# A two-layer hybrid encoder step: the narrow gate columns are projected together with their neighbours

**Trace summary.** How to read it: one execution, slowest core, us unless ns; L and a number is a source line. 1 busy time by engine, 2 the same in 40 slices (tenths; PEclk the granted TensorE clock), 3 DMA queues, 4 the chain that set the end, 5 groups by cost and what they waited for, 6 DMA issues and landing times. The chain is left out here.

```text
span 4008.1 us, 46460 instructions
## 1 busy us (share of the span) xinstructions
PE 3775.2 (94%) x17509; PEld 2176.3 (54%) x17509; DVE 1690.1 (42%) x2925; ACT 1090.4 (27%) x2792; POOL 404.8 (10%) x553
## 2 busy tenths in 40 slices
PE   6899999999979999998999499999999989799998
PEld 3455555555445555655554355545444449666665
DVE  2121222222135555544444244243344347487784
ACT  0211111121124444432221222223132226322322
POOL 0000000000000000000000010000000002344442
PEclk9899999999969999997999699999999998799999
DMA  5611221221163100003322511111111128955652
GB/s 177 235 59 61 76 65 53 74 71 51 32 164 88 27 23 19 10 11 138 105 84 61 215 43 48 51 50 61 45 53 37 53 69 247 257 144 155 180 141 81
DMA packets 346001, 362.15 MB, mean 90 GB/s; under 512 B 128228, under 2 KB 270095, under 8 KB 343631
## 3 DMA queue, kind: packets, MB, share of 16 engines
q1 hardware_dynamic: 303814, 305.44, 25.4%
q10 hardware_dynamic: 35112, 30.37, 2.5%
q0 software_dynamic: 6880, 23.73, 2.0%
HBM read 231.45 MB, written 128.01 MB: 90 GB/s over the span
## 5 line engine op out<-in xcount | busy, mean ns | idle before, releaser
L517 PE MATMUL a_bank<-a_w_in,a_hT 128*128 128x512 f32 (+5 forms) x2176 | 780.1, 514 | 2.2 <-ACT a_hT L607 2.2
L1837 PE MATMUL d_bank<-d_hT,d_w_in 128*128 128x512 f32 (+1 forms) x1920 | 726.4, 535 | 8.2 <-DMA d_w_in<-in_c_w_in 4.7
L517 PEld LDWEIGHTS a_bank<-a_w_in,a_hT 128*128 128x128 f32 (+1 forms) x2176 | 383.7, 188 | 374.2 <-issue 324.8
L1837 PEld LDWEIGHTS d_bank<-d_hT,d_w_in 128*128 128x128 f32 x1920 | 338.2, 194 | 358.5 <-issue 353.6
L970 PE MATMUL c_ps<-c_kT,c_q 96*128 96x512 f32 (+5 forms) x688 | 302.5, 574 | 22.8 <-DMA c_kT<-scratch_kT 14.7
L1843 PE MATMUL d_bank<-d_w_in,d_hT 128*128 128x512 f32 (+3 forms) x816 | 272.8, 485 | 0.0
L2657 PE MATMUL r_bank<-k_w_next,r_mixT 128*128 128x512 f32 (+1 forms) x544 | 252.6, 614 | 2.1 <-ACT r_mixT L2715 2.1
L1969 DVE SCALAR_TENSOR_TENSOR d_cv<-d_xb,k_wconv,d_cv 128x512 f32<-128x512 f32 (+1 forms) x360 | 237.0, 658 | 12.8
L1411 PE MATMUL m_bank<-m_w_out,m_mixT 128*128 128x512 f32 (+1 forms) x544 | 237.6, 595 | 0.7 <-ACT m_mixT L1495 0.7
L1967 DVE TENSOR_SCALAR d_cv<-d_xb,k_wconv 128x512 f32<-128x512 f32 (+1 forms) x120 | 52.9, 441 | 406.3 <-ACT d_xb L1910 398.6
L1187 DVE TENSOR_REDUCE c_part<-c_ps 128x1 f32<-128x1024 f32 (+9 forms) x144 | 137.7, 960 | 178.2 <-PE c_ps L970 175.8
(11 more groups left out here) (364 smaller groups left out, 4406.1 us busy)
## 6 DMA issues: line engine op xcount, KB each, us to landing
k_n_kv<-scratch_qkv SPq DMA_DIRECT2D x17, 1024.0 KB, 5.0
scratch_qkv<-d_ts SPq DMA_DIRECT2D x64, 256.0 KB, 2.3
a_w_ada<-in_c_w_ada SPq DMA_DIRECT2D x16, 768.0 KB
d_w_in<-in_c_w_in ACTq DMA_DIRECT2D x6, 2048.0 KB, 21.1
l_kT<-scratch_g_kT SPq DMA_DIRECT2D x17, 512.0 KB, 5.2
l_qT<-scratch_g_qT SPq DMA_DIRECT2D x17, 512.0 KB, 5.8
k_n_kT<-scratch_g_kT SPq DMA_DIRECT2D x17, 512.0 KB, 5.7
r_qT<-scratch_g_qT SPq DMA_DIRECT2D x17, 512.0 KB, 7.7
```

What stands on the lines that cost most here:

```text
L517: mm = nc.tensor.matmul(o[:n, 0:w], hT[u][:, k, :n], w_in[:, k, c0:c0 + w], start=(k == 0), stop=(k == KD - 1))
L1837: mm = nc.tensor.matmul(o[:, 0:w.w], w_in[:, k, w.a * P:(w.a + 1) * P], hT[w.r % 2][:, k, 0:w.w], start=(k == 0), stop=(k == KD - 1))
```

**Old kernel.**

| | before |
|---|---|
| median of 3 runs | 4013.32 us |
| span of the profiled execution | 4008.1 us |
| TensorE (PE) busy | 3775.2 us, 94% |
| VectorE (DVE) busy | 1690.1 us, 42% |
| ScalarE (ACT) busy | 1090.4 us, 27% |
| `gif` matmuls (128x8), layer 0 | 256 instructions of full tiles |
| `ab` matmuls (128x16), layer 1 | 256 instructions of full tiles |
| `z` matmuls (128x512), layer 1 | 512 instructions of full tiles |

**Computes.**

```python
IN_A_SIZES = (384, 256, 32, 256, 256, 512, 4, 4, 512, 1024)   # layer 0, 3240 columns
IN_C_SIZES = (3072, 8, 8, 1024)                               # layer 1, 4112 columns

# layer 0
q_a, c_new, kr_new, mq, mk, mv, mi, mf, mo, z = split_cols(h @ w_in, IN_A_SIZES)
li = (mi + b_i)
lf = jax.nn.log_sigmoid(mf + b_f)
mixed = jnp.concatenate([o_mla, hm], axis=-1) * jax.nn.silu(z)

# layer 1
qkv, a, bb, z = split_cols(h @ w_in, IN_C_SIZES)
g = -jnp.exp(a_log) * jax.nn.softplus(a + dt_bias)
beta = jax.nn.sigmoid(bb)
return (o @ w_out) * ...                                      # o is gated by silu(z)
```

**Patch.** In layer 0 the 8 gate columns are placed right behind the latent columns in the weight buffer (the source in memory is as before, so they come with a load of their own), and the `ckr` projection is 296 instead of 288 columns wide; `gif` is no projection of its own any more, and VectorE adds the bias from the `ckr` bank before it copies that bank. In layer 1 the 16 columns `a`, `b` and the 1024 columns of `z` are one range of 1040 columns, cut into thirds of 352, 344 and 344; the first third carries `a` and `b`, which VectorE copies out. `tz` and `zo` are 352 wide.

```diff
-C_Q, C_KV, C_MQ, C_MV, C_G, C_MO, C_Z, W_A = 0, 384, 672, 1184, 1696, 1704, 2216, 3240
+C_Q, C_KV, C_G, C_MQ, C_MV, C_MO, C_Z, W_A = 0, 384, 672, 680, 1192, 1704, 2216, 3240
+D_MQ, D_G = 672, 1696
...
-        SLOTS = ["qa", "ckr", "mqk", "mv", "gif", "mo", "z0", "q0", "q1", "v", "kT", "z1", "qT0", "qT1", "ada"]
+        SLOTS = ["qa", "ckr", "mqk", "mv", "mo", "z0", "q0", "q1", "v", "kT", "z1", "qT0", "qT1", "ada"]
...
+                s0 = D_MQ if name == "mlstm" else c0
+                sp.dma_start(w_in[:, :, c0:c1], io["a_w_in"][:, s0:s0 + c1 - c0].rearrange("(k p) n -> p k n", p=P)).then_inc(part_in[name], 16)
+                if name == "latent":
+                    sp.dma_start(w_in[:, :, C_G:C_G + 8],
+                                 io["a_w_in"][:, D_G:D_G + 8].rearrange("(k p) n -> p k n", p=P)).then_inc(part_in[name], 16)
...
-                proj(t, u, "ckr", C_KV, KVL + DR)
+                proj(t, u, "ckr", C_KV, KVL + DR + 8)
...
-                proj(t, u, "gif", C_G, 8)
...
+                nc.vector.tensor_tensor(K["mif"][:n, bass.ds(t, 1), :].rearrange("p a g -> p (a g)"),
+                                        o[:n, KVL + DR:KVL + DR + 8], K["b_if"][:n, :], ALU.add)
                 nc.vector.tensor_copy(ckr[:n, :], o[:n, 0:KVL + DR]).then_inc(free, 1)
...
+        AB = 2 * GH
+        THIRDS = [(0, 352), (352, 696), (696, AB + D)]
...
-        tz = sb("tz", [P, 512])
-        zo = sb("zo", [P, 512])
+        tz = sb("tz", [P, 352])
+        zo = sb("zo", [P, 352])
...
-                rest += [Item("z", q, j, half) for j in range(len(ROUNDS[q])) for half in range(2)] + \
-                        [Item("ab", q, j) for j in range(len(ROUNDS[q]))]
+                rest += [Item("z", q, j, third) for j in range(len(ROUNDS[q])) for third in range(3)]
...
-                elif w.kind in ("z", "ab"):
-                    c0, width = (GC + 16 + w.b * 512, 512) if w.kind == "z" else (GC, 16)
+                elif w.kind == "z":
+                    c0, c1 = THIRDS[w.b]
                     for k in range(KD):
-                        mm = nc.tensor.matmul(o[:n, 0:width], hT[w.r % 2][:, k, w.a * P:w.a * P + n],
-                                              w_in[:, k, c0:c0 + width], start=(k == 0), stop=(k == KD - 1))
+                        mm = nc.tensor.matmul(o[:n, 0:c1 - c0], hT[w.r % 2][:, k, w.a * P:w.a * P + n],
+                                              w_in[:, k, GC + c0:GC + c1], start=(k == 0), stop=(k == KD - 1))
...
                 elif w.kind == "z":
+                    skip, _, m = gate_columns(w)
                     dve.wait_ge(z_tanh, w.k + 1)
-                    ch.link(nc.vector.tensor_scalar(tz[:n, :], tz[:n, :], 1.0, 0.5, ALU.add, ALU.mult))
+                    if w.b == 0:
+                        nc.vector.tensor_copy(K["abb"][:n, ROUNDS[w.r][w.a], :], bank[w.bank][:n, 0:AB])
+                    ch.link(nc.vector.tensor_scalar(tz[:n, 0:m], tz[:n, 0:m], 1.0, 0.5, ALU.add, ALU.mult))
                     if w.k >= 1:
                         dve.wait_ge(st_z, 16 * w.k)
-                    nc.vector.tensor_tensor(zo[:n, :], bank[w.bank][:n, :], tz[:n, :], ALU.mult).then_inc(freed[w.bank], 1)
-                elif w.kind == "ab":
-                    dve.wait_ge(filled[w.bank], w.held)
-                    t = ROUNDS[w.r][w.a]
-                    nc.vector.tensor_copy(K["abb"][:n, t, :], bank[w.bank][:n, 0:16]).then_inc(freed[w.bank], 1)
+                    nc.vector.tensor_tensor(zo[:n, 0:m], bank[w.bank][:n, skip:skip + m], tz[:n, 0:m],
+                                            ALU.mult).then_inc(freed[w.bank], 1)
```

More of the change, by code:

```diff
@@ L390, in project_a @@
         bank = [ctx.enter_context(nc.psum_tensor(f"a_bank{i}", [P, 512], F32)) for i in range(4)]
-        PARTS = {"latent": (C_Q, C_MQ), "mlstm": (C_MQ, C_MO), "gate0": (C_MO, C_Z + 512), "gate1": (C_Z + 512, W_A)}
+        PARTS = {"latent": (C_Q, C_G), "mlstm": (C_MQ, C_MO), "gate0": (C_MO, C_Z + 512), "gate1": (C_Z + 512, W_A)}
         part_in = {name: sem(f"{name}_in") for name in PARTS}
+        part_dmas = {name: 32 if name == "latent" else 16 for name in PARTS}
         weights_in = sem("weights_in")
@@ L423, in _ @@
                 if name in names[2:]:
-                    sp.wait_ge(part_in[names[names.index(name) - 2]], 16)
+                    sp.wait_ge(part_in[names[names.index(name) - 2]], part_dmas[names[names.index(name) - 2]])
                 if name == "gate1":
@@ L427, in _ @@
                     load_wkv(sp, io, wk, wv, weights_in)
-                sp.dma_start(w_in[:, :, c0:c1], io["a_w_in"][:, c0:c1].rearrange("(k p) n -> p k n", p=P)).then_inc(part_in[name], 16)
+                s0 = D_MQ if name == "mlstm" else c0
[3 more added lines that the diff above has]
+                                 io["a_w_in"][:, D_G:D_G + 8].rearrange("(k p) n -> p k n", p=P)).then_inc(part_in[name], 16)
             def load_ada(t, u):
@@ L522, in loaded @@
                 if isinstance(t, int) and t == 0:
-                    pe.wait_ge(part_in[name], 16)
+                    pe.wait_ge(part_in[name], part_dmas[name])
             turn_x(0)
@@ L711, in body @@
                                                ALU.mult, ALU.mult).then_inc(lat_scaled, 1)
-                o, free = take("gif", t)
-                nc.vector.tensor_tensor(K["mif"][:n, bass.ds(t, 1), :].rearrange("p a g -> p (a g)"),
-                                        o[:n, 0:8], K["b_if"][:n, :], ALU.add).then_inc(free, 1)
                 dve.wait_ge(latT_done, t + 1)
@@ L1728, in project_c, with gate_columns @@
         zs = [w for w in work if w.kind == "z"]
-        banked = [w for w in work if w.kind in ("block", "z", "ab")]
+        banked = [w for w in work if w.kind in ("block", "z")]
+        def gate_columns(w):
+            c0, c1 = THIRDS[w.b]
+            skip = AB if w.b == 0 else 0
+            return skip, slice(c0 + skip - AB, c1 - AB), c1 - c0 - skip
         for group in (blocks, turns, xs_items, norms, zs):
@@ L1766, in _ @@
                     sp.wait_ge(freed[w.bank], w.held)
-                    sp.dma_start(sc["z"][row:row + w.n, w.b * 512:(w.b + 1) * 512], zo[:w.n, :]).then_inc(st_z, 16)
+                    _, cols, m = gate_columns(w)
+                    sp.dma_start(sc["z"][row:row + w.n, cols], zo[:w.n, 0:m]).then_inc(st_z, 16)
                 if w.kind != "turn":
@@ L1818, in _ @@
                 n = w.n
-                if w.kind in ("block", "z", "ab"):
+                if w.kind in ("block", "z"):
                     if w.r == 0:
@@ L1918, in _ @@
                         act.wait_ge(freed[z.bank], z.held)
-                    nc.scalar.activation(tz[:n, :], bank[w.bank][:n, :], ACT.Tanh, scale=0.5).then_inc(z_tanh, 1)
+                    skip, _, m = gate_columns(w)
+                    nc.scalar.activation(tz[:n, 0:m], bank[w.bank][:n, skip:skip + m], ACT.Tanh, scale=0.5).then_inc(z_tanh, 1)
                 elif w.kind == "turn" and w.a >= GH:
```

**Forecast.** The prediction took TensorE to bound both changed stages: 27 us from layer 0 plus 22 us from layer 1 made 49 us, less 1 to 3 us not arriving, giving 3966 us, between 3955 and 3980.

**Effect.** The kernel now needs 1.7% less time.

The changed kernel takes 3944.68 us (median of 4 runs, 3939.36 to 3950.95) against 4012.07 us (4 runs, 4002.69 to 4019.48): ratio 0.9831, 95% interval 0.9814 to 0.9849, so 67 us less. The forecast was 3966 us, 47 us less, with a range down to 3955: the direction was right, the gain larger than the range allowed.

A forecast was written before the change was run, and what follows sets the result against it.

The forecast's parts named there:

- the sum for layer 1: Layer 1: a tile's gate projections fall from 15.45 us to 14.2 or 14.0, saving 22 us over 17 tiles.
- Layer 0: Layer-0 projections: the 8 columns cost 1.70 us alone, 0.11 us with the latent ones; 27 us saved over 17 tiles.
- The fear that the extra load of 8 narrow columns would delay the first tile: Ahead of the first layer-0 tile: the added load costs time, part of a 1 to 3 us deduction.
- 1 to 3 us that would not arrive: Deducted from 49 us: extra load before the first tile, and layer 1's end, where the last small item waited for VectorE.
- a change of the clock: Layer 1: the prediction had no term for it; the 16 columns were priced at 1.71 us.
- 1.3 us a tile: Layer 1: saving per tile from replacing 15.45 us by thirds of 14.2 us in total, at the latent projections' rate.
- strongest way to the other side: Layer 1: single tz and zo pace each third at 6.87 us, losing 88 us, kernel about 4074 us; slower by over 0.2%: 0.03.

**Why the prediction was right on the saved work and too low in the size.**

The forecast was 47 us less (3966 us, at the lowest 3955); 67 us less were measured (3944.68 us). The step that failed is the sum for layer 1. The main cause of the gain is the one foreseen: on a saturated TensorE a projection of a few columns costs about what its 16 weight loads take, and as columns of a neighbour it costs almost nothing. The 8 columns of layer 0 took 1.70 us as a projection of their own and 0.10 us in the neighbour. With the layer-0 part alone (layer 1 as before) the kernel took 3985.95 us against 4013.85, 27.9 us less; with the layer-1 part alone (layer 0 as before) 3979.60 us, 34.3 us less.

Layer 0 was forecast at 1.59 us a tile and 27 us; 1.60 us and 27.9 us were measured. The fear that the extra load of 8 narrow columns would delay the first tile was empty: the first projection began at 119.92 us instead of 119.61, behind the same 2.21 us wait for ScalarE.

Layer 1 was forecast at 22 us, less 1 to 3 us that would not arrive. Three terms of that sum were wrong.

The first and largest was missing: a change of the clock stood in the sum at nothing. The narrow projection was priced at the 1.71 us that one takes between two wide ones. In one place of the kernel before, four stood in a row, and there the granted clock fell to a mean of 0.64 and was at 0.72 in the block behind, which cost 6.9 us. With the thirds in their place the clock stayed at 1.00 in all three profiles of a kernel that had them. Moving the narrow projections of the old kernel next to one another in three more places, at equal work, made it 16.3 us slower (4035.33 against 4019.03), with the fall in each. Spreading them took the fall out of that place, though a shorter one, of 1.7 us, came up behind a wait ahead of it, and the time moved by only 4.5 us (4009.32 against 4013.85). The loss was to be seen before the forecast: the eight items of the old kernel took 38.25 us in the trace where their prices add up to 34.3.

The second had the wrong sign. The 1 to 3 us taken off were for the extra load and for the end of layer 1, where the last narrow projection stood in a wait for VectorE anyway. It did, but the third that took its place stood in that wait as well: 4.78 us passed from the last gate item to the last transposes both times, so 2.9 us of a third's work cost no time.

The third was a size: 1.3 us a tile were forecast from the rate of the latent projections, and 1.53 measured (thirds of 4.73, 4.63 and 4.63 us, and 0.07 us less in the block behind). The tile of 64 rows, counted as a full one, saved 0.6 us.

25 us of work, 7 of clock and 3 at the end make 35; the layer-1 part alone measured 34.3. The forecast's strongest way to the other side, thirds paced by the one pair of gate buffers at the 6.87 us of a projection of 512 columns, did not occur: even eight in a row took 4.65 us each, which is TensorE's own time for them.

The two parts alone add to 62 us by the medians, the whole change gave 67 and, measured again, 66. The intervals of their ratios (18 to 30 us for the layer-0 part, 26 to 37 for the layer-1 part, 61 to 75 for the whole change) are wider than that difference. In the profiles most of it lies outside the two stages that the change touches. From the first layer-0 projection to the last, the layer-0 part alone took 26.1 us off, and the whole change 26.8 us in both of its profiles. From the first block of layer 1 to its last transposes, the layer-1 part alone took 34.5 us off, and the whole change 36.2 and 34.7. So the parts make 60.6 us there, and the whole change 63.0 and 61.5. Stages that no edit touches differ by up to 5 us from profile to profile: the one between the last layer-0 projection and the first matmul of the mLSTM stage took 697 to 702 us in the seven profiles, the stages from the last transposes of layer 1 to the end 717 to 722 us.

In the first profile of the whole change another 5.7 us lie where the mLSTM stage starts at half clock: the clock came back before its second set of small matmuls, so that 34.1 us passed to the first output projection instead of 39.8. The layer-0 part alone, with the same program up to there, had 39.8, and the whole change measured again 38.0. So it is not shown to belong to the change; as far as it goes into the 67 us, it is luck. Without it the time would be some 3950 us, still below the range.

**What to carry to other kernels.**

A projection of a few columns on a busy TensorE is priced by its weight loads: append the columns to a neighbour that has room in its bank, or cut neighbour and columns anew into equal parts. Where narrow matmuls must stay, place them between wide ones and not four of them behind one another. And before a sum is made from single prices, add them up over a stretch of the old trace: where the stretch is longer than its parts, look at the granted clock there.

**What the runs showed of the hardware that was not expected.**

TensorE's clock fell while the engine was never idle. In 64 instructions of 16 columns in a row, with weight loads busy the whole time (10.40 of 10.40 us in one place), the granted clock averaged 0.62 to 0.67 in every one of six places in three profiles, and the block of 512 columns behind them still took 8.3 to 9.9 us instead of 6.87. With a single group of 16 narrow instructions between wide ones the clock did not fall: in the kernel before it was 1.00 from 131 to 1112 us, through the layer-0 projections with one group of 8 columns in every tile, and from 2586 to 3277 us, through the layer-1 rounds with single groups of 16 columns.

At full clock the instructions of a group of 16 columns take 1.71 / 16 = 107 ns each on average, as those of 8 columns do (1.70 / 16 = 106 ns): the second one starts 29 ns behind the first, each later one 111 to 112 ns behind the one before. The Trainium skill, "TensorE: Matmul & The Clock Gate", section "LDWEIGHTS (loading the stationary operand)", gives a weight load in ns by its columns over 1.2, which comes to 107 ns for 128; the trace agrees to within 5 ns. At half clock this floor rises too: from 2569.99 to 2575.33 us, at a granted clock of 0.50, the kernel before started 25 such matmuls, one every 213 to 214 ns.
